# Attention with two interleaved streams: the sample's exponential moved behind the next prompt block's on ScalarE

## What was changed

On ScalarE, within the prompt attention, the sample's exponential (with the small one for the correction factor that follows it) is put off: instead of being issued in its third, it is noted in a list and issued right after the exponential of the next prompt block, or at the next third if that comes first. Beside the projections the order stays as it was, and no other engine's program changes.

```diff
+        pending = []
+
+        def late_weights():
+            while pending:
+                sample_weights(pending.pop())
+
         def attention():
...
                 out(h.activation(out=PTb[k % 3][:, 0:w], in_=src[:, 0:w], func=AF.Exp, scale=SCALE), "st", k)
+                late_weights()
                 if i == maxrow_at(j) and j + 1 < len(heads):
                     maxrow(j + 1)
                 yield
...
         def third(k):
             i = k // 3
+            late_weights()
             if i + 1 < NUNIT:
                 if k % 3 == 0:
                     sample_pages(i + 1)
+                elif k % 3 == 2 and k < H_PROJ:
+                    sample_weights(i + 1)
                 elif k % 3 == 2:
-                    sample_weights(i + 1)
+                    pending.append(i + 1)
```

## The program it belongs to

```python
def prompt_attention(...):          # causal, per block of 128 queries
    s = einsum('bqhd,bkhd->bhqk', qi, k) * ATTN_SCALE
    p = softmax(where(kpos <= qpos, s, -inf))
    return einsum('bhqk,bkhv->bqhv', p, v)

def step(carry, pid):               # sample attention, one page of 128 cache rows
    m, l, acc = carry
    s = scores(cache_kv_latent[layer, pid], cache_k_rope[layer, pid])
    m_new = maximum(m, max(s, -1))
    corr = exp(m - m_new)
    p = exp(s - m_new[..., None])
    acc = acc * corr[..., None] + einsum('bhtk,bkl->bhtl', p, c)
    return (m_new, l * corr + sum(p, -1), acc), None
```

## Baseline

| | us |
|---|---|
| median of 3 runs (lowest 3767.56) | 3769.12 |
| the profiled execution's own time | 3761.0 |
| its span, slowest core | 3759.5 |
| TensorE busy | 3026.0 (80%) |
| VectorE busy | 1985.6 (53%) |
| ScalarE busy | 1268.1 (34%) |
| GpSimd busy | 492.1 (13%) |

### One profiled run, no edit

How to read it: one execution, slowest core, us unless ns; L and a number is a source line. 1 busy time by engine, 2 the same in 40 slices (tenths; PEclk the granted TensorE clock), 3 DMA queues, 4 the chain that set the end, 5 groups by cost and what they waited for, 6 DMA issues and landing times.

```text
span 3759.5 us, 71643 instructions; the slowest of 8 cores (3733.4 to 3759.5 us)
## 1 busy us (share of the span) xinstructions
PE 3026.0 (80%) x24765; PEld 1769.2 (47%) x24952; DVE 1985.6 (53%) x3047; ACT 1268.1 (34%) x1770; POOL 492.1 (13%) x434
## 2 busy tenths in 40 slices
PE   0477877777867777777777769989868999999997
PEld 0245555555545555555555534444433444444444
DVE  0245555555546766666666626566523444344444
ACT  0144444444424444554445512323221121111221
POOL 2011111111111111111101112324250000000000
PEclk9799999989988999999999989999989999999999
DMA  9567777677796655564434482333394111101111
GB/s 167 137 128 143 154 145 152 124 128 149 128 178 112 100 88 96 107 125 83 92 71 84 89 170 90 124 118 124 101 172 101 57 57 45 40 34 57 57 45 43
DMA packets 186300, 395.69 MB, mean 105 GB/s; under 512 B 57954, under 2 KB 101090, under 8 KB 181346
## 3 DMA queue, kind: packets, MB, share of 16 engines
q0 software_dynamic: 71520, 194.93, 32.0%
q1 hardware_dynamic: 114436, 196.17, 17.4%
HBM read 497.31 MB, written 88.63 MB: 156 GB/s over the span
## 4 chain that ended last, share of the span: by engine, by line
PE 60%; issue 12%; DVE 10%; DMA 9%; ACT 6%; POOL 1%; another core or an unknown queue 1%; DVEq 1%; ACTq 0%; SPq 0%; POOLq 0%
PE ps_pair L388 30%; PE ps_pair L723 8%; PE ps_pair L586 7%; DMA sb_Xb<-pool,sb_ptT 4%; PE ps_pair L619 2%; PE ps_pair L486 2%; ACT sb_PTb L926 2%; PE ps_pair L510 2%; PE ps_one L644 2%; DVE sb_smx L1289 2%; ACT sb_XT L951 1%; DMA sb_w_f<-w_ff 1%; PE ps_pair L623 1%; PE ps_one L526 1%; PE ps_one L633 1%
## 5 line engine op out<-in xcount | busy, mean ns | idle before, releaser
L388 PE MATMUL ps_pair<-sb_h2Tb,sb_w_f 128*128 128x512 bf16 (+1 forms) x3111 | 633.5, 363 | 19.1 <-DVE sb_aT L1064 9.8
L1556 POOL DMA_INDIRECT sb_Xb<-pool,sb_ptT x256 | 243.4, 951 | 1685.3 <-PE ps_one L644 507.7
L388 PEld LDWEIGHTS ps_pair<-sb_h2Tb,sb_w_f 128*128 128x128 bf16 x3168 | 298.0, 99 | 351.6 <-issue 22.3
L586 PE MATMUL ps_pair<-sb_ident,sb_Xb 128*128 128x128 bf16 x4096 | 311.2, 243 | 138.3 <-ACT sb_Ps L940 69.8
L1035 ACT ACTIVATE sb_SIL<-ps_pair 128x512 f32<-128x512 f32 (+1 forms) x198 | 111.1, 561 | 783.9 <-PE ps_pair L388 777.8
L586 PEld LDWEIGHTS ps_pair<-sb_ident,sb_Xb 128*128 128x128 bf16 x4096 | 285.8, 111 | 161.1 <-issue 156.0
L951 ACT COPY sb_XT<-ps_pair 128x2048 bf16<-128x2048 bf16 x128 | 238.8, 1865 | 283.2 <-PE ps_pair L586 265.1
L940 ACT ACTIVATE sb_Ps<-ps_pair,sb_sm_n 128x1024 bf16<-128x1024 f32 (+1 forms) x136 | 145.4, 1069 | 540.5 <-DVE sb_sm_n L1291 392.0
L723 PE MATMUL ps_pair<-sb_w_f,sb_aT 128*128 128x512 bf16 x1423 | 314.5, 380 | 13.6 <-DMA sb_w_f<-w_ff 12.1
L926 ACT ACTIVATE sb_PTb<-ps_pair 128x1024 bf16<-128x1024 f32 x320 | 282.8, 897 | 118.6 <-PE ps_pair L510 58.9
L1064 DVE TENSOR_TENSOR sb_aT<-sb_SIL,ps_pair 128x512 bf16<-128x512 f32 (+1 forms) x198 | 127.0, 643 | 348.6 <-ACT sb_SIL L1035 345.3
(11 more groups left out here) (207 smaller groups left out, 4286.3 us busy)
## 6 DMA issues: line engine op xcount, KB each, us to landing
sb_w_f<-w_ff POOLq DMA_DIRECT2D x33, 512.0 KB, 36.8
x_d<-sb_R SPq DMA_DIRECT2D x33, 512.0 KB, 2.7
sb_RB<-x_d SPq DMA_DIRECT2D x33, 512.0 KB, 3.5
sb_xr<-xpT SPq DMA_DIRECT2D x64, 256.0 KB
sb_R<-xp SPq DMA_DIRECT2D x32, 512.0 KB, 4.4
yp<-sb_RB SPq DMA_DIRECT2D x32, 512.0 KB, 2.8
sb_wada<-w_ada POOLq DMA_DIRECT2D x24, 512.0 KB, 27.2
h2T_d<-sb_h2T SPq DMA_DIRECT2D x33, 256.0 KB, 2.9
```

The costliest lines, as they stand in the source:

```text
L388: m = h.matmul(o, lhs(kc), rhs(kc), start=kc == 0, stop=kc == KC - 1)
L586: m = h.transpose(o[:, (kc * TOK + j) * 128:(kc * TOK + j + 1) * 128], X[:, j * KVL + kc * 128:j * KVL + (kc + 1) * 128], ident[:])
L1556: h.indirect_dma_start(out=Xb[m % NXB][:, :], out_offset=None, in_=pool_d[g][:, :], in_offset=bass.IndirectOffsetOnAxis(ap=ptT[0:NPG, 2 * ...
```

## On the chip

The edit hardly moved the run time (+0.4%).

The changed kernel takes 3782.93 us (median of 7 runs) against 3767.56 us for the kernel before. The ratio is 1.004, with a 95% interval of 1.0026 to 1.0054: slower by 0.4%, and outside the range that was forecast.

A forecast was written before the change was run, and what follows sets the result against it. Attention was taken as bound by TensorE waiting on ScalarE through the PSUM ring, no engine saturated. 68 exponentials at 0.15 to 0.55 us make 10 to 37 us; taking 19 us gave 3750 us, range 3722 to 3776.

The forecast's parts named there:

- the range that was forecast: Whole kernel: 3722 to 3776 us around a predicted 3750 us; within 2% was given a chance of 0.91.
- a ring of three PSUM pairs opened in turn: Attention stage: no engine saturated; TensorE stops when ScalarE has not yet emptied the next of three PSUM bank pairs.
- about 0.4 us for each: Attention units: the sample's exponential would start about 0.4 us later, growing TensorE's first wait from 1.11 to 1.5 us.
- a second wait of TensorE: Attention unit, ahead of the transposes: TensorE's 0.54 us wait for the prompt block's exponential would disappear.
- The way to a slower kernel that the forecast named: Prompt scores after the sample's maximum release its pair 0.97 us later; 0.4 us staying in every unit gives 3796 us.
- The work of every engine stays the same: Whole change: nothing is removed, so each engine's work was claimed unchanged.
- The idea: Attention stage: the prompt exponential (0.97 us) would run in ScalarE's idle time (2.78 us) before the sample's.

## Afterwards

### Why the prediction was wrong

The main cause: with the prompt block's exponential ahead of it, the sample's exponential starts later after the running maximum that it needs (0.63 us as a mean, 0.21 us before). TensorE waits for the PSUM pair (two banks that TensorE fills and ScalarE empties) that this exponential releases, and it waits 31.7 us longer in the attention stage of a core (126.3 against 94.6 us, as a mean over the cores). The delay by itself, put into the kernel before by two small dummy instructions on ScalarE, gave the same 0.63 us, 28.6 us more waiting and a time 1.0116 times as long. What the new order wins back, 14.4 us of waits for the prompt's exponential (39.8 to 25.4), is less than half.

- What bounds the stage was read rightly: a ring of three PSUM pairs opened in turn, on which TensorE waits for ScalarE. TensorE's waits in the stage, counted from 0.15 us on, went from 233.3 to 247.0 us per core: those for the two exponentials changed by 31.7 less 14.4 us, all others together by 3.6 us the other way.
- The delay came out as forecast in the mean, in part by luck. A unit is one step of the sample attention; 70 of full width fall in the stage of a core. The forecast took about 0.4 us for each, and 0.42 us was measured (0.63 less 0.21). But in the unit from which the 0.4 was worked out the delay was 0.58 us (0.79 after the maximum instead of 0.21), in part because the prompt's exponential began 0.21 us after its scores were written, where the forecast let it begin at once. The mean is near 0.4 because 172 of the 560 units on the eight cores still started within 0.35 us of the maximum, while 329 started 0.7 to 1.2 us after it.
- ScalarE took the two in the order of the program: in one unit the maximum was ready at 1512.49 us of the changed kernel's trace, ScalarE started the prompt's exponential at 1512.53 and the sample's only at 1513.45; the median over all full units is 0.79 us after the maximum. The Trainium skill's "PSUM — Partial Sum Buffer" (Engine vs sequencer instructions) says that ScalarE's queue is strictly first in, first out; this trace agrees, with those 0.79 us.
- The step that failed: a second wait of TensorE, 0.54 us for the prompt block's exponential right behind the one for the sample's, was taken to stand in each of some 70 units and to disappear in each. It did disappear, but most units had none. On core 4 of the kernel before, TensorE waited for the sample's exponential in 64 of 70 full units, but only in 28 of the 70 did a wait for a prompt exponential follow within 3 us, 14.4 us in all: 0.21 us per unit instead of 0.54. After the change 3 such units were left, with 1.3 us. In other units TensorE first fills the released pair, with 16 page transposes for instance, and does not have to wait for the next pair. So the sum for a unit, 0.54 won less 0.4 lost, was in truth 0.21 won less 0.45 lost. One unit's timeline was carried over to all; the total of the waits for the prompt's exponential (about 40 us in the stage, over all the places where it occurs) was the bound that should have capped the gain, and the row for the very wait chosen, the transposes waiting for the prompt exponential, read 3.8 us in 8 waits.
- The way to a slower kernel that the forecast named, a PSUM pair released late because the prompt's scores come after the maximum, is near to what happened, at about half its price: of the 0.4 us of delay per unit, 0.25 us stayed (31.7 less 14.4 us, over 70 units). But its condition was too narrow. In 470 of the 560 units the prompt's exponential began before the maximum was ready, but in the median only 0.1 us before, so that its 0.97 us still kept the sample's exponential waiting.
- "The work of every engine stays the same" holds for the instructions, but TensorE's busy time in the stage rose by 6.8 us (827.3 to 834.1), because it spent 159.6 us at 1.2 GHz instead of 130.8. The stage grew by 13.0 us of time in which TensorE was not busy (240.5 to 253.5) and by these 6.8 us of slower work, together the measured 19.7 us but for rounding. These sums are of one profiled execution of each kernel, and that of the changed kernel took longer than usual (3790.23 us, against a median of 3782.93); by the medians the slowest core lost 15.4 us.
- The idea was sound where the prompt's exponential fits into the time that VectorE needs for the maximum (1.5 us). With the sample's value products moved behind the prompt's scores, so that these land about a microsecond earlier, the new order gave 3722 to 3746 us in four runs against 3751 us and more for the old order with the same move; and delaying the sample's exponential again brought 3766.41 us.

### What to carry to other kernels

When two evictions on one engine change places, look up which buffer the producer needs first, and ask for each eviction what it costs to come second: the one that releases the next buffer in the ring should start as soon as its data is there, unless the other one surely ends before that. Size the gain by the total of the waits that it can remove, over the whole stage and with their count, not by one timeline: a wait seen in one unit need not stand in the others (here it came in 28 of 70). If an instruction is to fill another engine's latency, first make its own data arrive early enough to fit, then change the order.

### What the runs showed of the hardware that was not expected

Waits of TensorE cost more here than their length, because the granted clock fell with them. Windows of the changed kernel, core 4 (stretch, its length, busy us and count of TensorE, its weight loads, VectorE, ScalarE and GpSimd; granted clock; DMA):

```profile
1512.50:1521.20 8.70, 4.97 (x73) 3.66 (x71) 4.26 (x6) 5.67 (x7) 1.88 (x2) 1.00 0.67 122
1521.20:1524.60 3.40, 3.40 (x21) 1.94 (x20) 1.78 (x2) 1.13 (x2) 0.00 (x0) 0.50 0.22 45
```

After a stretch in which TensorE was busy for 4.97 of 8.70 us, with the 1.95 us wait for the sample's exponential in it, it was granted 0.50, that is 1.2 GHz, just when it had work without a break.

Six kernels were profiled: the one before, the changed one, and four variants (the old order with the sample's exponential delayed by dummy instructions; the sample's value products moved behind the prompt's scores, in the old order, in the new one, and in the new one with the same delay). Over them the time at 1.2 GHz in the attention stage goes with TensorE's waits for the two exponentials, per core: 73.3 us with 105.2 us of waits, 107.3 with 120.5, 123.7 with 132.2, 130.8 with 134.4, 159.6 with 151.7, and 191.4 with 161.6.

The delay alone, in the old order, shows which way this works: but for the two short dummies nothing was changed, and one start moved by 0.42 us a unit. TensorE's time without work in the stage rose by 21.3 us (240.5 to 261.8), but the stage grew by 45.4 us; the other 24.1 us are TensorE's busy time (827.3 to 851.4), the same matmuls with 191.4 us instead of 130.8 at the lower clock. The cores of one execution differ in the same way: in the changed kernel core 0 spent 126.3 us at 1.2 GHz and was busy for 820.1 us in the stage, core 6 180.9 and 842.4.

The Trainium skill's "TensorE: Matmul & The Clock Gate" (A second HAM failure mode: psum-queue depth-cycling) describes a kernel that idles briefly between matmul groups as it cycles through PSUM banks, and whose clock swings between two levels so that throughput suffers. This case's traces agree, with 73 to 191 us per core at the lower level in stages of 1030 to 1113 us.
